# Row-half products, paired attention units and a reordered start and end in a three-layer kernel

## The chip, the cores and the metric

The kernel runs on one core of a Trainium2 chip. The core has five engines that run their own instruction streams side by side: TensorE (PE in the profile; PEld is its loading of weights), VectorE (DVE), ScalarE (ACT), GpSimd (POOL) and SyncE (SP), which here issues DMAs. They wait for each other by semaphores. SBUF is the on-chip memory of 128 partitions, PSUM the eight banks that TensorE writes its products to. The metric is the time of one execution on the device in microseconds (us), lower is better.

## The reference

One batch of 256 positions with 1024 features goes through two blocks. The first has a state-space (SSM) layer and a multi-head latent attention (MLA) layer; the second has sparse attention (NSA), a convolution branch, a feed-forward layer and a last gate (PLE). Everything is float32. What the change touches is in these lines:

```python
def ssd_mixer(...):                       # SSM layer, 32 heads of 64
    dt = softplus(dt_raw + dt_bias)
    a = dt * (-exp(a_log))
    ...
    seg = a_cum[..., :, None] - a_cum[..., None, :]      # in ssd_chunked
    decay_in = exp(where(causal, seg, -inf))
    cb = einsum('bctgn,bcsgn->bgcts', cc, bc)
    y_diag = einsum('bgcts,bgrcts,bcsgrp->bctgrp', cb, decay_in, xc)
    ...
    y = gated_group_rms_norm(y + d_skip * xs, z, norm_w, 8) @ out_w

def second_block(x, p, ...):
    z = rmsnorm(h, g_mix) @ w_in
    o_c, o_s, o_w = nsa_attention(...)    # 8 heads in 2 groups, width 64:
                                          # compressed, selected, window
    o = gates[0] * o_c + gates[1] * o_s + gates[2] * o_w
    y_a = o @ w_o_nsa
    y_b = silu(layernorm(conv31(...))) @ w_conv_out + b_conv_out
    h = h + (sigmoid(zm_a) * y_a + sigmoid(zm_b) * y_b) @ w_out
    ...                                   # feed-forward layer
    h = h + sigmoid(rmsnorm(h, g_ple) @ w_ple_gate) * (p @ w_ple)
    return rmsnorm(h, g_final)
```

## The kernel before

**Projections.** All weight matrices are cut into blocks of 128x128 and come from memory as 256 slabs of 8 blocks (128x1024, 512 KB), in the order in which they are used. SP loads a slab into a ring of six; ACT copies it to a rounded high part (`wh`, L1047), GpSimd subtracts to get the low part (`wl`, L533; the first two slabs are split by DVE, L1554), and PE multiplies each block three times, high by high (L581), low by high (L582) and high by low (L583), over 256 positions. A projection of eight blocks is 24 such matmuls, one of four blocks 12. Outputs go to three PSUM banks in turn (`PROJ_BANKS`); PE begins an output only when DVE or ACT has emptied the bank three outputs back.

**Order.** Each engine runs a list that is written out by hand; nothing is scheduled at run time. Small pieces of attention and norm work stand between the projections on PE, so that PE multiplies weights while DVE and ACT do the piece's elementwise part. These pieces have banks of their own: `PS_TR` (ps3), `PS_S` (ps4 and ps5), `PS_Y` (ps6) and `PS_M` (ps7).

**Start.** SP issues slab 0, the vector file (`vec`, all gains, biases and conv weights), x in four parts, slab 1, the constants, slab 2. PE runs 10 warm-up products, then the projection dt and the 32 convolution inputs xbc0 to xbc31. The first norm is applied late: products run on unscaled x, and DVE multiplies each output by the norm's factor (`late`, L1501) as it empties the bank (L1508). The dt steps (L1570 to L1572) are small DVE operations on 32 partitions in SBUF.

**SSM.** 16 pairs of heads. For pair j PE projects a gate tile, transposes x (L677), makes for each of two heads the decay logarithms (`decay`: one product of 128 rows by 384 columns, L686, of which only 64 rows carry data, and two products that add the causal mask, L689), and the outputs of the pair before (`head_out`, two heads in the two column halves, L708 and L709). Between them stand the group norm's sums (L618) and, in even iterations, its spread over partitions (`norm_spread`, L626), which waits for DVE's Newton iteration of the root (L1464 to L1469).

**NSA.** 16 units: 4 positions j in the group, 2 groups g, 2 types ty (selected, window). A unit is: scores in one bank of `PS_S` (`unit_scores`, L931; the keys `ksT` and `kwT` are kept per group with the other group's 64 rows zero) with the mask added (L934), maximum (DVE `nsa_max`, L1945 and L1946), exponentials (ACT `nprob`, L1343), scaling by gate over sum (DVE `nprob_scale`, L1957 to L1962), three transposes (PE, L944), a copy out of `PS_TR` (ACT `nprob_evac`, L1350) and the product with the values into one column half (PE `unit_accumulate`, L955 and L957). For each j there are also compressed scores (L914, L916), their weights (DVE `cmp_weights`, L1975 to L1981), a transpose (L962) and values (L967). Between the units stand 16 slots with a merge gate (eight blocks) or an output of the convolution branch (four blocks); the branch's layer norm (`n_ln`) has its sums after the first slot (L608).

**PLE and end.** For n from 0 to 7 PE projects the gate `pg{n}` and then the two-block product `pw{n}`; DVE and ACT make the sigmoid, the product and the addition, then the square for the last norm. After the last tile DVE sums, PE adds over partitions, DVE takes the root, PE spreads it, DVE scales the eight tiles (L1454) and SP stores them.

## Time and profile before

| | |
|---|---|
| median of 3 runs | 891.61 us (890.43 to 893.21) |
| profiled execution | 891.58 us, its span on the core 889.8 us |
| TensorE busy | 864.0 us, 97% of the span, 7027 matmul records |
| VectorE / ScalarE / GpSimd busy | 565.7 / 484.0 / 627.0 us |
| chain that ended last | TensorE 74%, VectorE 5%, GpSimd 4%, ScalarE 2% |
| DMA | 138.85 MB, mean 156 GB/s |

The time of an execution is a little longer than the span, which counts from the first instruction to the last. A matmul's recorded length is longer than the distance to the next one, because matmuls overlap in the engine; costs on PE are read from start to start. A row of a timeline with xN stands for N records in a row of one kind. In brackets stands the idle time ahead of a row and what ended it. TensorE has two clocks, 2.4 and 1.2 GHz; the granted clock is 1.00 or 0.50 in a window.

### The profile page before, as it was taken

The page shows a single profiled execution, that of the slowest core. Times are in us where ns is not written, and L with a number is a line of the kernel's source. Part 1 is how long each engine was busy: PE and PEld are TensorE (multiplying, and loading weights), DVE is VectorE, ACT ScalarE, POOL GpSimd, SP SyncE. Part 2 cuts the span into 40 slices and gives each one's busy share as a digit, 9 for nine tenths or more (in the row PEclk, how much of TensorE's full clock was granted, in tenths as well). Part 3 has the DMA queues.
Part 4 walks back from the last instruction along what each step waited for, and adds up shares of the span by engine and source line. Part 5 has one row for each costly group of instructions (what it writes and reads, how often), then busy time and mean ns, then how long its engine had stood idle before and what let it go on. Part 6 is the DMA issues. An engine that isn't in the chain of part 4 may idle for free.

```text
span 889.8 us, 18240 instructions
## 1 busy us (share of the span) xinstructions
PE 864.0 (97%) x7027; PEld 827.0 (93%) x7027; DVE 565.7 (64%) x1550; ACT 484.0 (54%) x919; POOL 627.0 (70%) x280
## 2 busy tenths in 40 slices
PE   7999999999999999999999999999999999999995
PEld 6999988889998899999999989888999999999994
DVE  5997757773243567677358997765556666641165
ACT  6654465664546456563755467665554444554351
POOL 3899755555997456473979798453777888889680
PEclk9999999999999999999999999999999999999997
DMA  8577633332775343443657576232565666667511
GB/s 318 183 214 218 187 116 96 96 95 51 217 226 152 116 143 105 134 119 96 184 172 213 166 207 205 87 120 71 167 169 173 190 180 186 183 191 220 181 48 48
DMA packets 38534, 138.85 MB, mean 156 GB/s; under 512 B 4272, under 2 KB 4272, under 8 KB 38448
## 3 DMA queue, kind: packets, MB, share of 16 engines
q1 hardware_dynamic: 38448, 137.69, 51.6%
q8 instruction: 56, 0.92, 0.4%
q14 instruction: 30, 0.25, 0.1%
HBM read 136.63 MB, written 1.05 MB: 155 GB/s over the span
## 4 chain that ended last, share of the span: by engine, by line
PE 74%; DVE 5%; POOL 4%; ACT 2%; issue 2%; DVEq 0%; ACTq 0%
PE ps L581 20%; PE ps L582 20%; PE ps L583 20%; POOL wl L533 4%; PE ps L931 2%; PE ps L802 1%; PE ps L626 1%; PE ps L955 1%; PE ps L608 1%; ACT wh L1047 1%; PE ps L826 1%; PE ps L798 1%; PE ps L708 1%; PE ps L775 1%; PE ps L944 1%
## 5 line engine op out<-in xcount | busy, mean ns | idle before, releaser
L533 POOL TENSOR_TENSOR wl<-raw,wh 128x1024 fp32r<-128x1024 f32 x254 | 611.4, 2434 | 221.7 <-ACT wh L1047 221.5
L581 PE MATMUL ps<-uh,wh 128*128 128x256 f32 x1248 | 353.8, 283 | 6.5 <-DVE ul L1544 2.7
L582 PE MATMUL ps<-ul,wh 128*128 128x256 f32 x1248 | 349.3, 280 | 0.0
L583 PE MATMUL ps<-uh,wl 128*128 128x256 f32 x1248 | 348.8, 279 | 0.0
L1047 ACT ACTIVATE wh<-raw 128x1024 fp32r<-128x1024 f32 x256 | 264.6, 1054 | 86.7 <-PE ps L583 83.2
L581 PEld LDWEIGHTS ps<-uh,wh 128*128 128x128 f32 x1248 | 235.0, 188 | 11.8 <-issue 3.3
L582 PEld LDWEIGHTS ps<-ul,wh 128*128 128x128 f32 x1248 | 235.1, 188 | 0.0
L583 PEld LDWEIGHTS ps<-uh,wl 128*128 128x128 f32 x1248 | 234.6, 188 | 0.0
L1702 DVE TENSOR_TENSOR h<-ps,h 128x256 f32<-128x256 f32 x32 | 13.6, 424 | 106.5 <-PE ps L583 106.3
L582 PE MATMUL ps<-ffl,wh 128*128 128x256 f32 x176 | 49.3, 280 | 0.0
L581 PE MATMUL ps<-ffh,wh 128*128 128x256 f32 x176 | 49.1, 279 | 0.0
L583 PE MATMUL ps<-ffh,wl 128*128 128x256 f32 x176 | 49.1, 279 | 0.0
L1609 DVE SCALAR_TENSOR_TENSOR ps<-cpad,vec,ps 128x256 f32<-128x256 f32 x120 | 48.7, 480 | 0.1
L1508 DVE TENSOR_TENSOR fraw<-ps,late 128x256 f32<-128x256 f32 x44 | 18.4, 421 | 38.6 <-PE ps L583 38.5
L1609 DVE SCALAR_TENSOR_TENSOR ps<-sraw,vec,ps 128x256 f32<-128x256 f32 x96 | 39.0, 479 | 0.0
L1609 DVE SCALAR_TENSOR_TENSOR ps<-fraw,vec,ps 128x256 f32<-128x256 f32 x88 | 38.1, 481 | 0.0
L581 PE MATMUL ps<-ogh,wh 128*128 128x256 f32 x128 | 36.1, 282 | 0.0
L581 PE MATMUL ps<-ynh,wh 128*128 128x256 f32 x128 | 36.1, 282 | 0.0
L583 PE MATMUL ps<-ynh,wl 128*128 128x256 f32 x128 | 35.8, 280 | 0.0
L583 PE MATMUL ps<-ogh,wl 128*128 128x256 f32 x128 | 35.8, 280 | 0.0
L582 PE MATMUL ps<-ogl,wh 128*128 128x256 f32 x128 | 35.7, 279 | 0.0
L582 PE MATMUL ps<-ynl,wh 128*128 128x256 f32 x128 | 35.7, 279 | 0.0
(359 smaller groups left out, 1761.1 us busy)
## 6 DMA issues: line engine op xcount, KB each, us to landing
raw<-slabs SPq DMA_DIRECT2D x256, 512.0 KB, 4.0
h<-x_fm SPq DMA_DIRECT2D x4, 256.0 KB, 6.4
out_fm<-outb SPq DMA_DIRECT2D x4, 256.0 KB, 2.2
cst<-shape_consts SPq DMA_DIRECT2D x1, 768.0 KB, 8.8
vec<-vectors SPq DMA_DIRECT2D x1, 303.5 KB, 3.9
pin<-p_fm SPq DMA_DIRECT2D x1, 256.0 KB, 5.5
```

What stands on the lines that cost most here:

```text
L533: nc.gpsimd.tensor_tensor(wl[:, s % PART_RING, :], raw[:, s % RAW_RING, :], wh[:, s % PART_RING, :].bitcast(f32), ALU.subtract).then_inc(s ...
L581: nc.tensor.matmul(res, w_h, a_h, start=first, stop=False)
L582: nc.tensor.matmul(res, w_h, a_l, start=False, stop=False)
L583: ins = nc.tensor.matmul(res, w_l, a_h, start=False, stop=last)
L608: ins = nc.tensor.matmul(PS_M[:, n.col + c:n.col + c + 1], src[:, b * P:(b + 1) * P], ones[:, 0:1], start=n.summed or k == g * per, stop=n ...
L626: ins = nc.tensor.matmul(n.rstd[:, b * P:(b + 1) * P], n.root[:, b:b + 1].broadcast_to([P, P]), ident, start=True, stop=True)
L708: nc.tensor.matmul(o[:, 0:T], xdt[:, j % 2, 0, e, :], m[:, 0:T], start=True, stop=False)
L931: nc.tensor.matmul(o[:, cols], nq[:, j, b * P:(b + 1) * P], key[:, g, 0:(b + 1) * P], start=b == 0, stop=False, skip_group_check=True)
L1047: nc.scalar.activation(wh[:, s % PART_RING, :], raw[:, s % RAW_RING, :], ACT.Copy)\
L1508: tt(dst, o[0:rows, 0:T], late[0:rows, :], ALU.mult).then_inc(sem("dve_evac"), 1)
L1609: return stt(dst, src, w, dst, ALU.mult, ALU.add)
L1702: tt(h[:, k, :], o[:, 0:T], h[:, k, :], ALU.add).then_inc(sem("dve_evac"), 1)
```

## The change

1. *Start.* SP loads the first two tiles of x and eight columns of the vector file first, then slab 0, the rest of x, slabs 1 to 3, the constants and the rest of the vector file, slab 4. ACT and DVE split x and the first slab in another order; 20 warm-up products in place of 10. The first five outputs use five banks, ps0, ps1, ps2, ps6 and ps3 (`FIRST_BANKS`, `bank_of`, `bank_left_by`), after that three in turn. The dt steps read and write the output's own bank; only two results go to SBUF.
2. *SSM.* The decays of two heads are made together (`decay_pair`): four masks, then two products of 64 rows each, one on rows 0 to 63 and one on rows 64 to 127; ACT makes a copy of the 64 rows of data for that (`decay_rows`). The head outputs stand ahead of the group norm's sums and spread; DVE makes the next decays ahead of the norm's tiles; the last pair's outputs come after seven blocks of the first output projection, not five.
3. *NSA.* Keys are kept in one 128-row tile for both groups. Units are ordered so that groups 0 and 1 of one j and type follow each other: `pair_scores` makes the scores of both in the two row halves and both banks, `pair_accumulate` the values of both in the two column halves. Four buffers hold scaled probabilities (`npn`). ACT copies the transposed blocks before it does merge gates; DVE does both maxima, both scalings and then the compressed weights. The layer norm's sums stand ahead of the first slot.
4. *PLE.* The products `pw` are one step behind the gates: pg0, pg1, the norm's spread, pw0, pg2, pw1 and so on.
5. *End.* PE finishes the sum of squares (the last tile's square is not added by DVE), runs nine warm-up products and spreads the root twice, the second time to `PS_TR`. ACT multiplies tiles 6 and 7 by the gain and copies the second spread, GpSimd multiplies these two tiles, DVE scales tiles 0 to 5. Stores go in the order of tiles 0, 2, 6, 4.

The core of the diff:

```diff
+FIRST_BANKS = [0, 1, 2, 6, 3]
+FINAL_DVE = 6
+WARM_END = 9
-WARM_UP = 10
+WARM_UP = 20
...
-            def decay(hd):
-                o = PS_S[hd % 2][:, 0:3 * P]
-                nc.tensor.matmul(o, sel[:, hd:hd + 1].broadcast_to([P, P]), acp[:], start=True, stop=False,
...
+            def decay_pair(hd):
+                for e in range(2):
+                    wait(pe, "decayed", hd + e - 1)
...
+                for e in range(2):
+                    r_ = slice(64 * e, 64 * e + 64)
+                    nc.tensor.matmul(PS_S[e][:, 0:3 * P], sel[r_, hd + e:hd + e + 1].broadcast_to([64, P]), acp[r_, :],
+                                     start=False, stop=True, skip_group_check=True).then_inc(sem("decay"), 1)
...
-            so_part(0, 0, SO_EARLY, [(5, last_pair)])
+            so_part(0, 0, SO_EARLY, [(7, last_pair)])
...
+            def pair_scores(p):
+                j, ty = divmod(p, 2)
...
+                wait(pe, "nprob_norm", 2 * p)
+                key = (ksT, kwT)[ty]
                 for b in range(TB):
                     cols = slice(0, P) if b == 0 else slice(P, 3 * P)
+                    for g in range(NSA_G):
+                        r_ = slice(64 * g, 64 * g + 64)
+                        nc.tensor.matmul(PS_S[g][:, cols], nq[r_, j, b * P:(b + 1) * P], key[r_, 0:(b + 1) * P],
...
             for x in range(NSA_UNITS):
-                j = x // 4
-                if x + 2 < NSA_UNITS:
-                    unit_scores(x + 2)
+                j, p = x // 4, x // 2
+                unit_transpose(x)
+                if x == 0:
+                    pe.wait_ge(sem("cmp_tr_read"), 1)
+                    norm_sum(n_ln)
...
                 elif x % 4 == 1 and j:
                     cmp_transpose(j)
-                if x + 1 < 16:
-                    unit_transpose(x + 1)
-                unit_accumulate(x)
+                if x % 2:
+                    pair_accumulate(p)
+                    if p + 2 < NSA_UNITS // 2:
+                        pair_scores(p + 2)
...
+            for _ in range(WARM_END):
+                nc.tensor.matmul(PS_TR[:, 0:P], ones[:], ones[:], start=True, stop=True)
...
+            ts(sp[H, 0, :], step_in, v("dt_bias", 0, SSM_H), None, ALU.add)
+            link(ts(step_neg, step_in, v("dt_bias", 0, SSM_H), -1.0, ALU.add, ALU.mult))
```

Where instructions now stand. On PE, in an even iteration of the SSM pairs (`acp` and `sel` are the decay product's data and selector, `root` the group norm's root, `mb` and `xdt` the head output's inputs), before:

```order
L686 MATMUL ps4<-acp_56,sel_57 128x384 [waits decayed]
L689 MATMUL ps4<-ident_b,mask_s 128x128 x2
L686 MATMUL ps5<-acp_56,sel_57 128x384 [waits decayed]
L689 MATMUL ps5<-ident_b,mask_s 128x128 x2
L626 MATMUL ps7<-cst,root 128x128 [waits norm_root]
L626 MATMUL ps7<-cst,root 128x128
L708 MATMUL ps6<-mb_69,xdt_64 64x256 [waits gated,xdt,decayed]
```

and after:

```order
L716 MATMUL ps<-ident_b,mask_s 128x128 x4
L720 MATMUL ps<-acp,sel 128x384 x2
L738 MATMUL ps<-mb,xdt 64x256
L739 MATMUL ps<-mb,xdt 64x128
L738 MATMUL ps<-mb,xdt 64x256
L739 MATMUL ps<-mb,xdt 64x128
L655 MATMUL ps<-cst,root 128x128 x2
```

Masks come first and serve both heads, the two products are side by side, and the spread of the root (now L655) stands behind the head outputs (L738, L739).

On PE, around the first compressed values and after a slot (`npn` and `npT` are probabilities before and after the transpose, `vsw` the values, `nq` queries, `cpn` the compressed weights), before, from the transposes of a unit's last neighbour to the scores of the next unit in that bank:

```order
L944 MATMUL ps<-cst,npn 128x128 x3
L955 MATMUL ps<-npT,vsw 64x256
L957 MATMUL ps<-npT,vsw 64x128
L967 MATMUL ps<-cpT,vc 128x128 x2
L931 MATMUL ps<-ksT,nq 128x128
L934 MATMUL ps<-mask_n,ident_b 128x128
L931 MATMUL ps<-ksT,nq 128x256
L934 MATMUL ps<-mask_n,ident_b 128x128
```

and after, with the compressed transpose of unit 5 (L995):

```order
L995 MATMUL ps<-cst,cpn 128x128
L988 MATMUL ps<-npT,vsw 64x256 x2
L988 MATMUL ps<-npT,vsw 64x128 x2
L961 MATMUL ps<-ksT,nq 128x128 x2
L961 MATMUL ps<-ksT,nq 128x256 x2
L965 MATMUL ps<-mask_n,ident_b 128x128 x4
L975 MATMUL ps<-cst,npn 128x128 x3
```

Values (L988) and scores (L961) of two units now stand together, once in two units, and the compressed transpose stands right ahead of them.

On DVE, for the second position's compressed weights (`nnm` maxima, `nrr` scaling factors), before:

```order
L1945 TENSOR_REDUCE nnm_109<-ps4 128x1 [waits nscore]
L1946 TENSOR_REDUCE nnm_109<-ps4 128x1
L1975 TENSOR_TENSOR cpn_114<-ps7,cst 128x128 [waits cmp_tr,cmp_exp]
L1976 TENSOR_REDUCE ps7<-cpn_114 128x4 [waits dve_chain]
L1977 TENSOR_SCALAR ps7<-ps7 128x4 [waits dve_chain]
L1978 RECIPROCAL ps7<-ps7 128x4 [waits dve_chain]
L1980 TENSOR_TENSOR ps7<-ps7,gates_102 128x4 [waits dve_chain]
L1981 TENSOR_TENSOR cpn_114<-cpn_114,ps7 128x128 [waits dve_chain]
L1957 RECIPROCAL ps4<-nrs_110 128x2 [waits nprob]
L1959 TENSOR_TENSOR nrr_111<-ps4,gates_102 128x2 [waits dve_chain]
L1961 TENSOR_SCALAR npn_128<-ps4,nrr_111 128x128 [waits nprob_tr,dve_chain]
L1962 TENSOR_SCALAR npn_128<-ps4,nrr_111 128x256
```

and after, for the third position (the second has the same order):

```order
L2004 TENSOR_REDUCE nnm_109<-ps5 128x1 [waits nscore]
L2005 TENSOR_REDUCE nnm_109<-ps5 128x1
L2016 RECIPROCAL ps4<-nrs_110 128x2 [waits nprob]
L2018 TENSOR_TENSOR nrr_111<-ps4,gates_102 128x2 [waits dve_chain]
L2020 TENSOR_SCALAR npn_128<-ps4,nrr_111 128x128 [waits nprob_tr,dve_chain]
L2021 TENSOR_SCALAR npn_128<-ps4,nrr_111 128x256
L2016 RECIPROCAL ps5<-nrs_110 128x2 [waits nprob]
L2018 TENSOR_TENSOR nrr_111<-ps5,gates_102 128x2 [waits dve_chain]
L2020 TENSOR_SCALAR npn_128<-ps5,nrr_111 128x128 [waits nprob_tr,dve_chain]
L2021 TENSOR_SCALAR npn_128<-ps5,nrr_111 128x256
L2034 TENSOR_TENSOR cpn_114<-ps7,cst 128x128 [waits cmp_tr,cmp_exp]
L2035 TENSOR_REDUCE ps7<-cpn_114 128x4 [waits dve_chain]
```

The weights (`cpn`, now from L2034) stood ahead of one scaling and stand behind two.

## Rows read from the trace of the kernel before

**Rows 1.** The page's first part: busy us (share of the span) x instructions

```profile
PE 864.0 (97%) x7027; PEld 827.0 (93%) x7027; DVE 565.7 (64%) x1550; ACT 484.0 (54%) x919; POOL 627.0 (70%) x280
```

**Rows 2.** Windows: stretch, its us, each engine's busy us (records), granted clock, DMA

```profile
0.00:6.00 6.00, 4.64 (x20) 4.34 (x20) 0.75 (x3) 2.34 (x2) 0.20 (x4) 1.00 0.65 203
6.00:9.40 3.40, 1.00 (x6) 0.81 (x6) 2.02 (x5) 1.92 (x5) 0.00 (x0) 1.00 0.98 366
9.40:12.80 3.40, 3.35 (x16) 3.28 (x16) 2.41 (x7) 3.40 (x9) 0.00 (x0) 0.50 1.01 419
541.58:624.20 82.62, 82.62 (x616) 71.96 (x615) 54.27 (x189) 52.16 (x145) 40.74 (x18) 1.00 0.37 111
```

**Rows 3.** What TensorE waits for: engine line <- releaser: us in total, times, longest

```profile
PE ps L626 <- DVE root L1469: 5.3, 8, 2.5
...
PE ps L708 <- DVE gb L1684: 0.5, 1, 0.5
```

**Rows 4.** Timeline of PE, start: start us, us, engine line operation [idle <-releaser]

```profile
13.76 0.39 PE L581 MATMUL ps<-uh,wh 128*128 128x256 f32 x1 [0.34 <-DVE wl L1554]
...
22.30 0.38 PE L581 MATMUL ps<-uh,wh 128*128 128x256 f32 x1 [0.96 <-DVE sp L1508]
...
25.87 0.38 PE L581 MATMUL ps<-uh,wh 128*128 128x256 f32 x1 [0.48 <-DVE sraw L1508]
```

**Rows 5.** Timeline of VectorE, the dt steps

```profile
22.65 2.38 DVE L1571 TENSOR_SCALAR sp<-sp 32x256 f32<-32x256 f32 x1
```

**Rows 6.** Timeline of PE, one odd iteration of the SSM pairs

```profile
178.55 0.42 PE L686 MATMUL ps<-acp,sel 128*128 128x384 f32 x1
178.81 0.28 PE L689 MATMUL ps<-ident_b,mask_s 128*128 128x128 bf16 x2
...
179.30 0.56 PE L618 MATMUL ps<-ones,sq 128*128 128x1 f32 x4
179.78 0.66 PE L708 MATMUL ps<-mb,xdt 128*64 128x256 f32 x4
...
180.59 0.39 PE L581 MATMUL ps<-uh,wh 128*128 128x256 f32 x1
```

**Rows 7.** Timeline of PE, MLA: products with 64-row halves (L798)

```profile
343.70 0.49 PE L815 MATMUL ps<-cst,pn 128*128 128x128 f32 x3
344.12 0.93 PE L798 MATMUL ps<-kr,qr 64*128 64x128 f32 x8
344.98 0.71 PE L802 MATMUL ps<-kn,qn 128*128 128x128 f32 x3
```

**Rows 8.** Timeline of PE, one NSA unit: values, scores, next projection

```profile
582.49 0.65 PE L955 MATMUL ps<-npT,vsw 128*64 128x256 f32 x2
...
583.28 0.49 PE L931 MATMUL ps<-ksT,nq 128*128 128x128 f32 x2
...
584.18 0.37 PE L581 MATMUL ps<-cnh,wh 128*128 128x256 f32 x1
```

**Rows 9.** Timeline of VectorE, NSA: weights, scaling, maximum, take; a wait

```profile
546.47 0.29 DVE L1975 TENSOR_TENSOR cpn<-ps,cst 128x128 f32<-128x128 f32 x1 [0.16 <-ACT ps L1354]
...
547.96 0.17 DVE L1957 RECIPROCAL ps<-nrs 128x2 f32<-128x2 f32 x1
...
549.02 0.28 DVE L1945 TENSOR_REDUCE nnm<-ps 128x1 f32<-128x128 f32 x1
...
549.59 0.42 DVE L1508 TENSOR_TENSOR gm<-ps,late 128x256 f32<-128x256 f32 x1
...
584.26 0.17 DVE L1957 RECIPROCAL ps<-nrs 128x2 f32<-128x2 f32 x1 [2.15 <-ACT ps L1343]
```

**Rows 10.** Timeline of ScalarE, the layer norm's squares

```profile
553.39 1.34 ACT L1060 ACTIVATE sq<-ccv 128x256 f32<-128x256 f32 x4 [1.70 <-DVE ccv L1921]
```

**Rows 11.** Timelines at the end: PE's spread in PLE, VectorE's last outputs

```profile
851.68 0.71 PE L626 MATMUL ps<-cst,root 128*128 128x128 f32 x4 [1.32 <-DVE root L1469]
...
883.99 3.22 DVE L1454 SCALAR_TENSOR_TENSOR outb<-h,vec,ps 128x256 f32<-128x256 f32 x8 [1.32 <-PE ps L626]
```

More of the change, by code:

```diff
@@ L156, in weight_jobs @@
         add(f"fd{n}", "w_down_2", n * P + r(P), "dve")
-    for n in range(KD):
-        add(f"pg{n}", "w_ple_gate_2", n * P + r(P), "dve")
-        add(f"pw{n}", "w_ple_2", n * P + r(P), "dve")
+    for n in range(KD + 1):
+        if n < KD:
+            add(f"pg{n}", "w_ple_gate_2", n * P + r(P), "dve")
+        if n:
+            add(f"pw{n - 1}", "w_ple_2", (n - 1) * P + r(P), "dve")
     return jobs
@@ L545, in _ @@
                                 .then_inc(sem("norm_lo"), 1)
+            pool.wait_ge(sem("final_copy"), 1)
+            for k in range(FINAL_DVE, KD):
+                pool.wait_ge(sem("final_gain"), k - FINAL_DVE + 1)
+                nc.gpsimd.tensor_tensor(outb[:, k, :], outb[:, k, :], late[:], ALU.mult).then_inc(sem("final_rest"), 1)
         @block.tensor
@@ L559, in project_part @@
                 for o in range(j.out, j.out + j.n_out):
-                    if o >= PROJ_BANKS and k0 == 0:
-                        who, n = freed[o - PROJ_BANKS]
+                    if bank_left_by(o) is not None and k0 == 0:
+                        who, n = freed[bank_left_by(o)]
                         wait(pe, f"{who}_evac", n)
-                outs = [psum[(j.out + t) % PROJ_BANKS] for t in range(j.n_out)]
+                outs = [psum[bank_of(j.out + t)] for t in range(j.n_out)]
                 n_cols = j.wide * P
@@ L1014, in _ @@
                 project(f"fd{n}", tile_of(ffh), tile_of(ffl), (lambda k: wait(pe, "ff_lo", k + 1)) if n == 0 else None)
-            for n in range(KD):
-                project(f"pg{n}", u, u_lo, parts_then_sum(n_ple) if n == 0 else None)
-                project(f"pw{n}", tile_of(ph), tile_of(pl), (lambda k: wait(pe, "p_lo", 1)) if n == 0 else None)
-                if n == 0:
+            for n in range(KD + 1):
+                if n < KD:
+                    project(f"pg{n}", u, u_lo, parts_then_sum(n_ple) if n == 0 else None)
+                if n == 1:
                     norm_spread(n_ple)
-            norm(n_fin2)
+                if n:
+                    project(f"pw{n - 1}", tile_of(ph), tile_of(pl), (lambda k: wait(pe, "p_lo", 1)) if n == 1 else None)
+            pe.wait_ge(sem("sq_added"), n_fin2.a0 + KD - 2)
+            wait(pe, "norm_sq", n_fin2.t0 + KD)
+            for b in range(TB):
+                c = slice(b * P, (b + 1) * P)
+                nc.tensor.matmul(PS_M[:, b:b + 1], n_fin2.sum[:, c], ones[:, 0:1], start=True, stop=False)
+                ins = nc.tensor.matmul(PS_M[:, b:b + 1], n_fin2.sqb(KD - 1)[:, c], ones[:, 0:1], start=False, stop=True)
+            ins.then_inc(sem("norm_sum"), 1)
+            for _ in range(WARM_END):
+                nc.tensor.matmul(PS_TR[:, 0:P], ones[:], ones[:], start=True, stop=True)
+            norm_spread(n_fin2)
+            for b in range(TB):
+                ins = nc.tensor.matmul(PS_TR[:, b * P:(b + 1) * P], root[:, b:b + 1].broadcast_to([P, P]), ident,
+                                       start=True, stop=True)
+            ins.then_inc(sem("final_spread"), 1)
         @block.scalar
```

316 lines of the change are left out of this document (165 added, 151 removed).

## The prediction

> **What bounds the kernel now.** I read the page's busy times first, then windows by stage, then the list of what TensorE (PE) waits for, then timelines of the places that the diff touches. PE is busy for 864.0 of 889.8 us [rows 1], so two things can save time: the 25.8 us in which PE stands still, and PE work that is slower than it has to be. The windows show both [rows 2]. In the first 13 us PE is nearly empty for one stretch (1.00 of 3.40 us busy) and runs at a granted clock of 0.50, the lower of its two levels, in the next. In the sparse-attention (NSA) stage it is busy for 82.62 of 82.62 us while VectorE (DVE) has 54.27 and ScalarE (ACT) 52.16. At the end PE waits again, 2.5 for the last root [rows 3]. So in NSA only shorter PE work gains, until DVE or ACT become the limit; at the two ends only shorter chains between engines gain. The profiled run took 891.58 us, the median of the runs is 891.61, so I subtract from 891.6.
>
> **Start.** The fourth convolution output starts at 25.87 [rows 4]. What holds it is DVE: PE waits for its copies out of the three banks (0.96 and 0.48 [rows 4]), and one small TENSOR_SCALAR of the dt steps, 32x256, took 2.38 [rows 5]. The change gives the first five outputs five banks, so none of the four waits for an evacuation, and moves the dt steps to PSUM. What is left is the second slab's split. Its load now stands behind 2.0 MB (x, two slabs) where it stood behind 2.3 MB; at the 419 GB/s of rows 2 that is 0.7 sooner, and ACT and DVE have less ahead of it. The second output started at 13.76 [rows 4]; I put it at 12.4 to 13.0. An output takes 25.87 - 22.30 less the 0.48 of waiting and the last matmul's 0.28, 2.8. Three of them, and 0.5 to 0.7 each for the norm's sum and spread (a spread is 0.71 in rows 11), put the fourth at 22.0 to 22.6, 3.3 to 3.9 sooner. The constants and most of the vector file move behind slab 3, past three slab loads on SP's queue; at 419 GB/s the 4.6 MB up to slab 4 are in by about 13, before anything at 22 wants them. Against it: after the first output PE idles up to 1.9 for the second slab, and a stretch with PE busy for a third of its time is what came before the low clock in rows 2. In the low stretch 16 matmuls took 3.35, 0.21 each; half of it, 1.7, is lost. DVE also has five outputs to empty in place of three and catches up slowly. I take **3.0** (2.2 to 4.2).
>
> **SSM decays.** Two heads now take 0.75 (178.55 to 179.30 [rows 6]): two full-height products of 0.26 each (178.55 to 178.81) and four mask matmuls, so 0.22 for the masks. After: four masks, then two 64-row products. That 64-row halves run side by side is shown in another place, the rotary products: 8 records in four pairs take 0.86 [rows 7]; and two 64-column head outputs, 8 records, take 0.81 (179.78 to 180.59 [rows 6]). So a pair costs one product, 0.26. Entering halves costs something: the three transposes ahead of the rotary products take 0.42 (343.70 to 344.12 [rows 7]), where three of 0.105 (half of 0.21) would be 0.32, so 0.1. The head outputs, halves by columns already, follow directly, so I count one change more per pair: 0.58 in all, 0.17 saved, 16 pairs, **2.7**. Bounds: no price for the change, 0.48, 4.3; halves one after the other, 0.84, -1.5.
>
> The Trainium skill, page "TensorEngine Tiling (Array Packing)", section Key Properties, says that changing the tiling mode drains TensorE. It speaks against this part; the trace has the 0.1 of rows 7 for it. By a drain as long as the single matmul at 584.18 [rows 8], 0.37, the 16 changes would cost 4.3 more and this term would be below zero.
>
> **SSM waits.** PE waited 5.3 in 8 waits for a norm's root [rows 3], of which the last norm has 2.5 [rows 3] and the PLE norm 1.32 [rows 11]; six in the SSM make 1.5. The head outputs (0.81) now stand ahead of these waits of 0.2 to 0.3, and DVE makes the next decays ahead of the norm's tiles, for which nothing on PE is due soon. Gain **1.5** (1.0 to 1.5). The last pair waits 0.5 for a gate [rows 3] and moves two blocks (0.7) later: **0.5**. SSM in all **4.7** (1 to 6).
>
> **NSA, work removed.** Per unit before: values 0.79 (582.49 to 583.28), scores 0.90 (583.28 to 584.18) [rows 8]. Two groups side by side: values 0.81 for both (the form of the head outputs [rows 6]); scores 0.86 [rows 7], four masks 0.22 and a change 0.1, 1.18. Eight pairs: 8 x (1.58 - 0.81) = 6.2 and 8 x (1.80 - 1.18) = 5.0, and 8 x 0.1 for a change that falls away where scores follow values: **12.0**. Four memsets and two half-height copies on DVE go too; DVE idles in this stage, so they count nothing.
>
> **NSA, waits added.** The stage has no idle time because work covers every wait. Three covers go. (a) The layer norm's sum now stands ahead of the first slot, not behind its 2.8. ACT waited 1.70 for DVE's centring before the squares, which last 1.34 [rows 10]; together 3.0, and PE has 1.18 of scores, 0.42 of transposes and the sum's own first matmuls in between: 1.2. Everything later on PE stands behind it. (b) The compressed weights (1.49, 546.47 to 547.96) now stand on DVE behind two maxima (0.57 each), the wait for the exponentials (2.15) and two scalings (1.06 each) [rows 9]: from a pair's scores 1.14 + 2.15 + 2.12 + 1.49 = 6.9. PE awaits them at units 5, 9 and 13. In between it has values of 0.5, six transposes (0.84) and two slots, of 2.8 and 1.4 (units 5, 13) or 1.4 twice: 5.5, 4.1, 5.5. At unit 5 DVE is 2.1 later by five operations of 0.42 [rows 9] of the convolution branch. Waits 3.5, 2.8, 1.4. (c) Such waits beside small matmuls can bring the low clock: one fall, 1.7. Sum 1.2 + 7.7 + 1.7 = 10.6. Copying the transposed blocks ahead of the gates on ACT keeps the values themselves from waiting. Net **1.4**. Bounds: only (a) left, 10.8; two falls more and every chain 1 us longer, -5.
>
> **PLE and end.** The root wait of 1.32 [rows 11] has a second gate projection (2.8) ahead of it now; 0.2 may be left for the first gate's bank, which leaves only after the spread: **1.1** (0.5 to 1.3). At the end DVE loses the last addition of squares (0.5 with its hand-over) and scales 6 tiles, not 8 (3.22 for 8 [rows 11], so 0.8), while ACT and GpSimd make the other two: 1.3. Against it stand 9 warm matmuls, 18 records, where 10 were 20 records in 4.64 [rows 2]: at that pace 4.2, against 2.5 of root chain [rows 3], so 1.7 of delay; at twice that pace none. I take **0.5** (-0.4 to 1.3).
>
> **Sum.** 3.0 + 4.7 + 1.4 + 1.1 + 0.5 = 10.7, so **880.9 us**.
>
> **Rivals.** (1) *The NSA chains stay hidden.* DVE's 54 and ACT's 52 of 82.62 leave room, and four probability buffers let scalings run ahead of the transposes. NSA then gives 10.8, not 1.4: 871.5. Against it: the scores of a pair wait for the scaling of the pair before, in the same two banks. (2) *More low-clock stretches, longer chains.* The start gives 2.2, SSM 3.2, NSA -2, PLE 0.8, the end -0.4: 3.8, so 887.8. For it: rows 2 show how little it takes, and shorter PE work with the same DVE work leaves more holes. (3) *The halves do not pay*, one after the other or with a drain at each change, and the change doesn't do what it says: SSM -1.5 + 2.0, the 12.0 of NSA gone but most of its new waits covered again, about -3, the rest as above: 3.0 + 0.5 - 3 + 1.6 = 2.1, 889.5. Rows 6 and 7 speak against it. (4) *Slower:* the NSA pair becomes a ring, from scores over maxima, exponentials and scalings back to the scores in the same two banks, with DVE operations held up as in rows 5. A pair takes 82.62 / 8 = 10.3 now; the other parts bring 9.3, so it decides from (82.6 + 9.3) / 8 = 11.5 a pair. The ring is 1.2 + 1.14 + 2.15 + 2.12 = 6.6, about 9 with weights and takes; one operation of 2.38 in each pair would bring it there, and at 12.0 the time is 891.6 - 9.3 + 13.4 = 895.7.
>
> **How the numbers follow.** 0.3% (2.7 us) is about what a measurement of this kernel can tell from no change. Forecast (876 to 884) 0.44; rival 1 (868 to 876) 0.18; rival 2 (884 to 889) 0.28; rival 3 0.06; rival 4 0.04. The range 870 to 887 leaves out rivals 3 and 4, the best end of rival 1 and the far end of rival 2. Faster by over 0.3%, under 888.9: 0.44 + 0.18 + 0.27 = 0.89; within 0.3%: 0.07; slower 0.04.
>
> **What would show it.** Start: fourth convolution output at 22.0 to 22.6, dt steps under 0.5. SSM: no wait for root, 0.58 from the first mask to the head outputs. NSA: values of two groups 0.81, scores 1.2 a pair, the stage at 81, waits at the compressed transposes of units 5, 9 and 13 and at the layer norm's sum. PLE: no wait over 0.5. End: the warm matmuls within the root chain. The forecast is wrong if halves do not start together (rival 3), if the NSA stage is under 74 (rival 1), or if more than two stretches of it show the low clock (rival 2).

## The result, and the profile after

The changed kernel takes 888.14 us, median of 7 runs (884.15 to 889.69), against 891.92 for the kernel before, median of 7 (890.43 to 893.21). The medians differ by 3.8 us, 0.4%. The ratio of all the runs is put at 0.9939, with a 95% interval of 0.9921 to 0.9957, faster by 0.6%. The seven runs fall into two groups, three at 884.2 to 885.4 and four at 888.1 to 889.7, and the median lies in the upper one. The prediction was 880.9 us with a range of 870 to 887, so the sign was right, the gain by the medians was a third of what was forecast, and the time lies outside the range by 1.1 us. The profiled execution is the median run itself, 888.14 us, with a span of 886.4.

The span cut into stages, at the first matmul of the operation named (the last stage from the last matmul of the last projection to the end):

| stage, and where it begins | before | after | change | forecast |
|---|---|---|---|---|
| start and convolution inputs (0) | 108.62 | 105.19 | -3.43 | -3.0 |
| SSM pairs (first transpose of x) | 88.96 | 85.61 | -3.35 | -4.2 |
| SSM output, MLA, inputs of the second block | 343.89 | 344.18 | +0.29 | -0.5 |
| NSA (the transpose ahead of the first compressed scores) | 82.49 | 86.46 | **+3.97** | **-1.4** |
| merge, w_out, feed-forward | 222.23 | 222.23 | 0.00 | 0 |
| PLE | 30.75 | 29.62 | -1.13 | -1.1 |
| end | 12.85 | 13.06 | +0.21 | -0.5 |
| sum | 889.8 | 886.4 | -3.4 | -10.7 |

The 4.7 that was forecast for the SSM is divided in the table: its last term, 0.5 for the last pair, belongs to the outputs that stand in the first output projection. Start and PLE came out nearly as forecast. The NSA stage went the other way and accounts for 5.4 of the missing 7.3, the SSM pairs for 0.85, the stretch behind them for 0.8, the end for 0.7; the start gave 0.4 more.

The first part of the page after, which answers to [rows 1]:

```profile
PE 859.8 (97%) x7073; PEld 825.8 (93%) x7073; DVE 561.0 (63%) x1541; ACT 486.5 (55%) x923; POOL 628.4 (71%) x282
```

TensorE is busy 4.2 us less, which is more than the whole gain of 3.4 in the span; 26.6 us of idle time are left, where 25.8 were before. Where it went shows in the windows of the NSA stage, first the whole stage, then parts of it (columns as in [rows 2]: length, busy time and records of PE, PEld, DVE, ACT and POOL, granted clock, DMA share and GB/s; a clock between 0.50 and 1.00 is the mean of a window that has both levels; the windows of a whole stage begin and end about 0.1 late):

```profile
535.08:621.54 86.46, 76.21 (x615) 66.92 (x614) 54.79 (x189) 51.75 (x145) 39.51 (x18) 0.92 0.35 104
545.20:548.60 3.40, 2.60 (x24) 2.35 (x23) 2.02 (x5) 2.38 (x8) 1.20 (x1) 1.00 0.59 171
548.60:552.00 3.40, 3.40 (x22) 3.40 (x22) 2.69 (x19) 3.40 (x11) 2.32 (x1) 0.67 0.18 75
...
572.40:575.80 3.40, 1.94 (x15) 1.76 (x15) 2.59 (x10) 3.40 (x12) 1.94 (x1) 1.00 0.00 0
575.80:579.20 3.40, 0.85 (x3) 0.48 (x5) 2.59 (x11) 1.43 (x4) 2.78 (x2) 0.68 0.51 146
579.20:582.60 3.40, 3.40 (x22) 2.19 (x19) 0.83 (x3) 0.49 (x2) 0.00 (x0) 0.50 0.58 165
592.80:596.20 3.40, 1.73 (x15) 1.52 (x13) 2.52 (x11) 2.96 (x11) 3.13 (x2) 1.00 0.01 2
596.20:599.60 3.40, 2.20 (x13) 1.32 (x15) 1.79 (x7) 0.28 (x1) 1.61 (x1) 0.70 0.82 195
```

The fourth row of [rows 2] had 82.62 of 82.62 busy at clock 1.00. Now TensorE is busy for 76.21 of 86.46, so 10.25 are idle, and the mean clock is 0.92. (The window in [rows 2] runs 0.24 into the next stage; the stage itself was 82.49, all of it busy.) Three stretches have the low clock. Ahead of each TensorE had stood still: 0.80 of 3.40 idle before the first, 1.46 and 2.55 in a row before the second, 1.67 before the third. What it waited for (us in total, times, longest):

```profile
PE ps L995 <- DVE cpn L2040: 7.8, 3, 3.4
...
PE ps L975 <- ACT npT L1400: 1.7, 1, 1.7
...
PE ps L637 <- ACT sq L1108: 0.8, 1, 0.8
```

The compressed weights (`cpn`) make 7.8 of it, at units 5, 9 and 13. Where nothing waits, a pair looks like this on PE (values of two units, scores of two, masks, next transposes):

```profile
556.85 0.87 PE L988 MATMUL ps<-npT,vsw 128*64 128x256 f32 x8
557.65 0.93 PE L961 MATMUL ps<-ksT,nq 64*128 64x128 f32 x8
558.51 0.40 PE L965 MATMUL ps<-mask_n,ident_b 128*128 128x128 bf16 x4
558.74 0.50 PE L975 MATMUL ps<-cst,npn 128*128 128x128 f32 x3
```

Values 0.80 and scores with masks 1.09 for both groups, where [rows 8] had 0.79 and 0.90 for one. The same pair behind the wait at unit 5, at the low clock:

```profile
578.35 0.48 PE L995 MATMUL ps<-cst,cpn 128*128 128x128 f32 x1 [3.43 <-DVE cpn L2040]
...
580.24 1.65 PE L961 MATMUL ps<-ksT,nq 64*128 64x128 f32 x8
581.82 0.61 PE L965 MATMUL ps<-mask_n,ident_b 128*128 128x128 bf16 x4
582.22 0.85 PE L975 MATMUL ps<-cst,npn 128*128 128x128 f32 x3
```

Scores and masks take 1.98 here (580.24 to 582.22), not 1.09.

At the start, the second output and the fourth convolution output on PE (answering to [rows 4]):

```profile
13.18 0.38 PE L610 MATMUL ps<-uh,wh 128*128 128x256 f32 x1 [1.29 <-DVE wl L1612]
...
22.66 0.28 PE L610 MATMUL ps<-uh,wh 128*128 128x256 f32 x1
```

13.18 was 13.76, 22.66 was 25.87. The dt steps on DVE, answering to [rows 5]:

```profile
20.94 0.47 DVE L1631 TENSOR_SCALAR sp<-ps,vec 32x256 f32<-32x256 f32 x1
21.34 0.47 DVE L1632 TENSOR_SCALAR ps<-ps,vec 32x256 f32<-32x256 f32 x1
```

Both now take 0.47; before, the second took 2.38. The SSM's decays of a pair, from the transposes of x to the head outputs, answering to [rows 6]:

```profile
172.69 0.38 PE L706 MATMUL ps<-cst,xs 128*128 128x128 f32 x2
172.91 0.39 PE L716 MATMUL ps<-ident_b,mask_s 128*128 128x128 bf16 x4
173.23 0.44 PE L720 MATMUL ps<-acp,sel 64*128 64x384 f32 x2
173.60 0.66 PE L738 MATMUL ps<-mb,xdt 128*64 128x256 f32 x4
```

The four masks start 0.32 ahead of the 64-row products, and those hold PE for 0.37. The end on PE, warm products and the first spread:

```profile
876.38 3.24 PE L1065 MATMUL ps<-ones 128*128 128x128 f32 x18
879.40 1.06 PE L655 MATMUL ps<-cst,root 128*128 128x128 f32 x4
```

The 18 records run into the low clock: 3.24 long and 3.02 to the spread, while the root is ready on DVE at 878.96, 0.44 ahead of the spread.

### The profile page after: what moved, and what is told of

Its sections match the earlier page's. It is cut to its first block, busy times and chain, and to the rows that moved or that the text cites. A ratio compares the mean times of both kernels' runs of the same rounds, so it can differ in the third digit from the quotient of the medians.

```text
span 886.4 us, 18328 instructions
## 1 busy us (share of the span) xinstructions
PE 859.8 (97%) x7073; PEld 825.8 (93%) x7073; DVE 561.0 (63%) x1541; ACT 486.5 (55%) x923; POOL 628.4 (71%) x282
## 4 chain that ended last, share of the span: by engine, by line
PE 74%; DVE 5%; POOL 4%; ACT 3%; issue 2%; POOLq 0%; ACTq 0%; DVEq 0%
PE ps L610 20%; PE ps L612 20%; PE ps L611 20%; POOL wl L556 4%; PE ps L830 1%; ACT wh L1095 1%; PE ps L738 1%; PE ps L637 1%; PE ps L655 1%; PE ps L988 1%; PE ps L961 1%; PE ps L854 1%; PE ps L826 1%; PE ps L803 1%; PE ps L720 1%
```

## Experiments

Ratios are to the kernel before, run on the same chip in turn. Stages are named as in the table above. One profile was taken of each kernel, so a stage's time is that of one execution. How much that can differ shows in the NSA stage, the same code in five of the kernels: it took 86.46 in the changed kernel, 86.31 with decays one head at a time, 87.96 with three banks, 84.01 without warm products and 83.88 with the SSM order undone. The shortest and the longest as one window:

```profile
538.92:622.80 83.88, 73.52 (x615) 64.67 (x614) 54.77 (x189) 51.81 (x145) 39.60 (x18) 0.96 0.35 107
537.83:625.79 87.96, 77.69 (x615) 68.35 (x614) 54.87 (x189) 51.86 (x145) 39.53 (x18) 0.90 0.33 102
```

The idle time is the same, 10.36 and 10.27 (10.24 to 10.27 in the other three). What differs is TensorE's busy time for the same 615 records, and it is longer where the granted clock is lower.

**The NSA rewrite undone.** The sparse-attention stage as before, all else as changed.

```diff
-            def pair_scores(p): ...            # and pair_accumulate, npn[4], one key tile
+            def unit_scores(x): ...            # unit_accumulate, npn[2], keys per group
-            # ScalarE and VectorE loops by pairs
+            # ScalarE and VectorE loops by units
```

> The changed kernel with the sparse-attention (NSA) stage as it was before (units one by one, old key tiles, old orders on ScalarE and VectorE); start, SSM, PLE and end stay changed. Theory: the pairs shorten TensorE's work by 12 us but lose 10.2 to waits and about 5.8 to low-clock stretches, so the stage as a whole costs 4.0 (86.6 against 82.6 us). Then this kernel takes about 884.1 us, its stage is 82.6 +- 0.4 with the granted clock at 1.00 throughout and no idle time. Rival: the stage is longer because of what comes ahead of it (loads, splits), not because of the pairs; then it stays at 86 or more here and the time at 888.

Measured: 884.18 us (883.37 to 887.8, 4 runs), ratio 0.9928 (0.9904 to 0.9953). The stage as one window:

```profile
534.21:616.69 82.48, 82.48 (x615) 71.82 (x614) 54.25 (x189) 52.17 (x145) 40.54 (x18) 1.00 0.37 110
```

82.48 long, all of it busy, at full clock. So the rewrite as it stands makes the stage 4.0 us longer in the changed kernel's profile (1.4 to 5.5 in the five executions), and nothing ahead of it does. The medians, 884.18 and 888.14, differ by 4.0 too, but on two chips; the two ratios have overlapping intervals, so by the runs alone the two kernels are not told apart. The rest of the change is worth 7.5 by the medians (891.66, the median before on this chip, less 884.18).

**Only the order on VectorE.** One edit in the changed kernel:

```diff
+                if p % 2 == 0 and j:
+                    cmp_weights(j)
                 for y in range(x + 2, min(x + 4, NSA_UNITS)):
                     nprob_scale(y)
-                if p % 2 == 0 and j:
-                    cmp_weights(j)
```

> The changed kernel with one edit on VectorE: the compressed weights stand ahead of the two scalings, not behind them. Theory: the waits at units 5, 9 and 13 (3.43, 2.87, 1.47) shrink by the two scalings, 2.1 each, to 1.3, 0.8 and 0; without holes of 3 us the clock stays up in two of the three low stretches, which gives back another 3 to 4. Time 879 to 881. Rival A: the weights wait for ScalarE's compressed exponentials or for the unit's own exponentials all the same, and the waits stay within 0.5 of now: 887 to 888. Rival B: the scalings, now 1.5 later, hold the transposes and scores instead: 885 to 888, with new waits at the transposes.

Measured: 880.61 us (876.64 to 884.22, 4 runs), ratio 0.9873 (0.9839 to 0.9908). The profiled execution was the fastest of them. Its stage:

```profile
534.96:610.95 75.99, 70.77 (x615) 62.87 (x614) 54.16 (x189) 51.48 (x145) 39.29 (x18) 1.00 0.39 118
```

76.0, in place of 86.46, with the clock at 1.00 all through. Busy time of the same 615 records is 70.77. That splits the stage of the changed kernel: 70.77 of work, 76.21 - 70.77 = 5.4 by which the low clock stretches it, and 10.25 of waits. The intervals of the two kernels' ratios do not overlap. What waits are left at unit 5:

```profile
571.32 0.52 PE L975 MATMUL ps<-cst,npn 128*128 128x128 f32 x3 [1.67 <-ACT npT L1400]
...
573.84 0.33 PE L995 MATMUL ps<-cst,cpn 128*128 128x128 f32 x1 [0.59 <-DVE cpn L2040]
575.11 0.87 PE L988 MATMUL ps<-npT,vsw 128*64 128x256 f32 x8 [0.94 <-ACT npT L1400]
```

The wait for the weights shrank from 3.43 to 0.59. Those at units 9 and 13 are gone. The one ahead of the transposes (1.67) stayed, and three for a copied block (0.94 here, 0.99 and 0.24 later) came up ahead of the values; with the 0.80 ahead of the layer norm's sums that makes 5.2. Rival B was right in kind, though its waits stand at the values and not at the transposes, and its price is small. In the other three runs the mean granted clock was 0.991 to 0.996, against 0.998 in the profiled one, and their times are 3 to 8 us longer. They have no profile, so whether their clock fell in this stage is not shown.

**The clock by itself.** Products that nobody reads, in the waits of the changed kernel (shown for the compressed transposes):

```diff
             def cmp_transpose(j):
+                fill((0, 13, 11, 5)[j], 4 * j + 2)   # j > 0; ones by ones, bank of the next output
                 wait(pe, "cmp_prob", j + 1)
...
+                    fill(3, 0)                       # ahead of norm_sum(n_ln)
...
+                if x == 5:
+                    fill(6, 5)                       # ahead of unit_transpose(5)
```

> The changed kernel with products nobody reads put into TensorE's five waits of the NSA stage (3 ahead of the layer norm's sums, 6 ahead of unit 5's transposes, 13, 11 and 5 ahead of the compressed transposes of units 5, 9 and 13; each is two records of 0.107 at full clock, so they fit the waits), in the bank of the next output. The waits' causes stay. Theory: the holes bring the low clock and the low clock costs about 4 to 6 of the 86.6; with TensorE busy through the waits the granted clock stays 1.00, the stage takes 81 to 83 and the time is 883 to 884.5. Rival: the low clock only stretches work that would wait anyway; then the stage stays at 86 and the time at 888.

Measured: 884.65 us (882.48 to 885.25, 4 runs), ratio 0.9915 (0.9899 to 0.9932). The stage, then two stretches at the layer norm's sums and two around unit 5:

```profile
536.67:618.97 82.30, 80.45 (x691) 72.85 (x690) 54.52 (x189) 51.70 (x145) 39.49 (x18) 0.98 0.36 109
550.20:553.60 3.40, 3.40 (x22) 3.40 (x22) 2.70 (x19) 3.40 (x11) 2.33 (x1) 0.68 0.16 65
553.60:557.00 3.40, 3.40 (x26) 3.40 (x26) 1.66 (x6) 1.36 (x4) 2.42 (x2) 0.82 0.48 159
573.50:576.90 3.40, 2.98 (x26) 2.82 (x26) 2.21 (x9) 3.40 (x13) 1.56 (x1) 1.00 0.00 0
576.90:580.30 3.40, 2.88 (x25) 2.56 (x25) 2.97 (x12) 1.46 (x3) 3.17 (x2) 1.00 0.38 118
```

The stage takes 82.30, as the theory has it, though no chain is shorter. That is 4.2 less than in the changed kernel, and 1.6 to 5.7 less than in the five executions with the same chains; 70.77 of work and 10.25 of waits without any low clock would make 81.0. Around unit 5 the clock stays at 1.00. One low stretch is left behind the layer norm's sums (0.68 and 0.82), although the fills left only 0.13 of the wait there; in two of the five executions the whole 0.80 was waited at this place and no low stretch followed. So that wait alone does not decide it, and what does stays open. The median gained less than the stage, and the interval of the ratio just overlaps that of the changed kernel. In this profile the stages ahead of NSA were 1.6 longer, with a wait in MLA 2.2 longer that has to do with neither (below).

**Layer norm's sums behind the first slot again**, together with the weights ahead of the scalings.

```diff
                 unit_transpose(x)
-                if x == 0:
-                    pe.wait_ge(sem("cmp_tr_read"), 1)
-                    norm_sum(n_ln)
...
+                if x == 0:
+                    pe.wait_ge(sem("cmp_tr_read"), 1)
+                    norm_sum(n_ln)
-                if x == 1:
+                elif x == 1:
                     norm_spread(n_ln)
```

> The edit of the run before that one (compressed weights ahead of the scalings) and one more: the layer norm's sums stand behind the first slot again, as before the change. Theory: the wait of 0.80 ahead of the sums goes, and with it the first low stretch (548.6 to 553, which costs about 1.7): 2 to 2.5 less than with the weights alone, 877 to 879. Rival: the sums themselves, 16 records of one column, are what precedes the low clock, wait or no wait; then the stretch stays and only 0.8 is gained.

Measured: 878.65 us (876.37 to 880.63, 4 runs), ratio 0.9852 (0.9829 to 0.9875), faster than the kernel before and than the changed one. The median is 2.0 under that of the weights alone, as expected, but the intervals overlap, and the stage in the two profiles is 75.69 against 76.00. The waits:

```profile
PE ps L854 <- ACT pT L1276: 2.5, 1, 2.5
PE ps L975 <- ACT npT L1400: 2.4, 1, 2.4
PE ps L988 <- ACT npT L1400: 2.2, 3, 1.0
```

The 0.8 ahead of the sums is gone, and the wait at unit 5's transposes grew from 1.7 to 2.4: the same copy of a transposed block is due at the same time, and TensorE only arrives there sooner. What the sums' place is worth in time is not settled by this; the medians would allow 2, the stages 0.3.

**Decays one head at a time**, with all the new orders.

```diff
-                decay_pair(2 * j + 2)
+                decay(2 * j + 2)       # 128 rows by 384 columns, then two masks
+                decay(2 * j + 3)
```

> The changed kernel with the decays of one head at a time again (one product of 128 rows and two masks per head); all orders stay changed. Read in the trace from the first transpose of x in the SSM pairs to the first block of their output projection, 85.6 us in the changed kernel. What the prediction had (0.17 saved per pair): 88.3. Theory after the trace, in which a pair takes 0.69 and not 0.58 because leaving the row halves costs 0.10 as entering them does: 86.6 to 86.9. The median within the noise of the changed kernel, 887 to 890.

Measured: 887.9 us (4 runs), ratio 0.9958 (0.9940 to 0.9977). The SSM stage is 86.07, so the pairing of the decays saves 0.46, less than even the reading of the trace gave. One iteration's decays, to the head outputs:

```profile
172.87 0.38 PE L706 MATMUL ps<-cst,xs 128*128 128x128 f32 x2
173.01 0.42 PE L715 MATMUL ps<-acp,sel 128*128 128x384 f32 x1
173.27 0.28 PE L718 MATMUL ps<-ident_b,mask_s 128*128 128x128 bf16 x2
...
173.84 0.66 PE L737 MATMUL ps<-mb,xdt 128*64 128x256 f32 x4
```

0.97 from the transposes to the head outputs (172.87 to 173.84); with pairs it is 0.91 (172.69 to 173.60, above). The product that is saved is 0.26. Three things eat most of it. The full-height product starts 0.14 behind the start of two transposes, that is, beside the second of them, while masks behind transposes start 0.22 behind it: 0.08. Going from masks into the 64-row halves adds 0.09 (0.149 from the last mask's start, where one mask follows another at 0.056). The way out of them into the 64-column halves adds 0.11, but going there from full-height masks costs 0.09 here as well, so that makes little difference. About 0.07 an iteration is left, 1.1 in all; 0.2 of it goes at the very first pair of decays, and the projections between, the same code in both, came out 0.45 longer in the profile with pairs.

**Three banks for the first outputs.**

```diff
-FIRST_BANKS = [0, 1, 2, 6, 3]
+FIRST_BANKS = [0, 1, 2]
```

> The changed kernel with three banks for the first outputs too; load order, split order and dt steps in PSUM stay. The fourth convolution output starts at about 22.7 in the changed kernel, 25.87 before. Theory: banks and shorter dt steps share the gain, and with three banks the third output waits for dt's evacuation and the fourth for the first's: 24.2 to 25.2. Rival: loads and splits made the gain alone, then it stays within 0.3 of 22.7.

Measured: 892.08 us (9 runs), ratio 0.9989 (0.9970 to 1.0008). The first stage takes 107.94, 2.75 more. The third convolution output waits as expected:

```profile
22.47 0.39 PE L610 MATMUL ps<-uh,wh 128*128 128x256 f32 x1 [2.32 <-DVE sp L1633]
```

The fourth starts at 25.41, a little later than expected and close to the 25.87 of before. So of the 3.43 that the start gained, the five banks make 2.75; loads, split order and dt steps in PSUM the other 0.7. The rival falls.

**No warm products at the end.**

```diff
-WARM_END = 9
+WARM_END = 0
```

> The changed kernel without the nine warm products at the end. From the last projection's last matmul to the end of the span the changed kernel took 13.1 in its profile (warm products at the low clock, 3.24) and 12.1 in a profile where they ran at the full clock (2.25); before it was 12.85. Theory: the warm products gain about 0.7 where they hold the clock and lose 0.4 where they do not, so without them 12.5 to 12.9 with both spreads at the low clock. Rival: they only cost; then 12.1 or less.

Measured: 887.08 us (9 runs), ratio 0.9945 (0.9917 to 0.9973); end 12.99 us. That is neither: nearly as long as with warm products at the low clock (13.06 to 13.15 in seven profiles). Where the warm products ran at the full clock the end took 12.14 to 12.17 (three profiles, the run with the weights first among them), with the spread

```profile
868.43 0.71 PE L655 MATMUL ps<-cst,root 128*128 128x128 f32 x4 [0.39 <-DVE root L1526]
```

0.71 long in place of 1.06. So, against one profile without them, they gain 0.8 when the clock holds through them and lose up to 0.2 when it does not.

**The SSM order undone**, decays in pairs.

```diff
                 decay_pair(2 * j + 2)
-                head_out(2 * j)
-                head_out(2 * j + 1)
                 if j % 2 and j >= 3: ...
                     group_sum((j - 3) // 2)
                 if j % 2 == 0 and j >= 4:
                     norm_spread(n_grp[(j - 4) // 2])
+                head_out(2 * j)
+                head_out(2 * j + 1)
...                                             # VectorE
-                decayed(2 * j + 2); decayed(2 * j + 3)
                 norm_tiles(n_grp[(j - 4) // 2])
+                decayed(2 * j + 2); decayed(2 * j + 3)
```

> The changed kernel with the SSM order as before: TensorE's norm sums and spread ahead of the head outputs, VectorE's norm tiles ahead of the next decays. Decays stay in pairs. Theory: the six waits for the root come back, 0.2 to 0.3 each, and the stretch from the first transpose of x to the output projection grows from 85.6 by 1.2 to 1.8. Rival: the shorter decays or VectorE's order cover them; then it grows by less than 0.5.

Measured: 893.16 us (9 runs), ratio 1.0011 (0.9990 to 1.0031). The SSM stage is 90.27, 4.66 more, three times what was expected, and longer than before the change (88.96). An even iteration:

```profile
181.30 0.44 PE L720 MATMUL ps<-acp,sel 64*128 64x384 f32 x2
182.13 0.71 PE L655 MATMUL ps<-cst,root 128*128 128x128 f32 x4 [0.39 <-DVE root L1526]
182.77 0.66 PE L738 MATMUL ps<-mb,xdt 128*64 128x256 f32 x4
```

The root's wait is 0.39 (six of them make 2.5). Behind a wait the spread takes 0.64 to the head outputs, where it takes 0.47 in the new order: 1.0 in six. And the path changes tile shape once more, from 64 rows to the full array and then to 64 columns, 0.07 an iteration. With the two kernels above this makes a table of four, one profile each: old decays and old order 88.96, paired decays in the old order 90.27, new order with single decays 86.07, both 85.61. The order carries the gain; in the old order the pairs lose 1.3.

**ScalarE's copies ahead of the compressed exponentials**, on top of the kernel with the weights and sums moved.

```diff
                 nprob_evac(x)
+                if p and p % 2 == 0:
+                    cmp_exp(j)
+                if p and x - 1 in GATES_BETWEEN:
+                    merge_gate_by_tanh(GATES_BETWEEN[x - 1])
...
-                if p % 2 and j + 1 < NSA_J:
-                    cmp_exp(j + 1)
...
-                if x + 1 in GATES_BETWEEN:
-                    merge_gate_by_tanh(GATES_BETWEEN[x + 1])
```

> The kernel of e4 (compressed weights ahead of the scalings, layer norm's sums behind the first slot) with another order on ScalarE at the end of each pair: the copy of the finished values and the next pair's first transposed block now stand ahead of the compressed exponentials and of the second merge gate. In e4 TensorE waited 2.44 ahead of unit 5's transposes because that copy stood behind an exponential that waited for VectorE. Theory: this wait goes and the weights come about 1 us later after it, so the NSA stage, 75.7 in e4, gets to 73.5 to 75, without a hole of more than 1.5 us, and the median to 875 to 878 with less spread than e4 (876.4 to 880.6). Rival: the wait only moves to the compressed transpose of unit 5, and stage and time stay within 0.5 of e4.

Measured: 881.68 us against 893.57 on this chip (5 and 9 runs), ratio 0.9863 (0.9839 to 0.9886); the stage 80.27. The theory fell. The rival was right that the wait only moves, but not that the stage stays: it is 4.6 longer than without this edit. The wait ahead of unit 5's transposes is gone, and stands at the compressed transpose and at the values.

```profile
571.07 0.52 PE L975 MATMUL ps<-cst,npn 128*128 128x128 f32 x3
...
574.60 0.33 PE L995 MATMUL ps<-cst,cpn 128*128 128x128 f32 x1 [1.59 <-DVE cpn L2040]
576.68 1.55 PE L988 MATMUL ps<-npT,vsw 128*64 128x256 f32 x8 [1.75 <-ACT npT L1400]
```

Two holes of 1.6 and 1.75 follow within 2 us of each other, and the low clock is back there (values 1.55 long, not 0.87).

**Holes filled in the kernel with weights and sums moved.**

```diff
+                if j == 1:             # in cmp_transpose(j)
+                    fill(2, 6)
...
+                if x == 5:
+                    fill(9, 5)         # ahead of unit_transpose(5)
...
+                    if x in (5, 9):
+                        fill(4, x + 1) # ahead of pair_accumulate
```

> The kernel of e4 with products nobody reads in the four holes that its NSA stage has left (9 ahead of unit 5's transposes, 2 ahead of the compressed transpose and 4 ahead of the values of units 5 and 9; 0.21 each at full clock). No chain becomes shorter. Theory: e4's runs spread over 4 us (876.4 to 880.6, granted clock 0.993 to 0.998) because these holes bring the low clock in some executions; with the holes filled its stage is 75.7 to 76.5 in every run, the ratio to the kernel before 0.981 to 0.984 (e4: 0.9852) and the spread under 2.5 us. Rival: e4's spread comes from elsewhere (the 2.5 us wait for the last MLA head's probabilities, the end), and ratio and spread stay as they are.

Measured: 879.88 us against 893.47 (5 and 9 runs), ratio 0.9834 (0.9811 to 0.9858), the lowest ratio here; the stage 75.79. The ratio is as expected, though its interval overlaps that of the kernel without fills. The spread (877.42 to 880.89) is not: 3.5, where it was 4.3 without fills. The profile has full clock in all of NSA, but the 2.5 wait in MLA, a low stretch behind it, and the low clock at the end. That speaks for the rival, that most of the spread comes from elsewhere; how much the holes in NSA bring is not settled.

## Why the prediction was right or wrong

**The step that failed** is the last of "NSA, waits added": (c), one fall of the clock, 1.7. The work removed was forecast at 12.0; by the busy time at full clock it is 82.49 - 70.77 = 11.7. The waits (a) and (b) were forecast at 8.9; the trace has 10.25. Of them the three for the compressed weights, put at 3.5, 2.8 and 1.4, came to 3.4, 2.9 and 1.5, and the layer norm's at 0.8 for 1.2; what was missed is 1.67 ahead of unit 5's transposes, where ScalarE's copy of a block stands behind the finished values' copy, a merge gate and an exponential, an order that the prediction had looked at only for the values. But the clock fell in three stretches, not in one, and cost 5.4, not 1.7. Work, waits and clock together give 82.49 - 11.7 + 10.25 + 5.4 = 86.4. With the weights ahead of the scalings the stage is 76.0, 7.9 below the shortest of the five executions without that edit, and the time is lower too, clear of the noise: that VectorE's order made most of the loss is shown, not only argued. That the clock has a share of its own, the five executions show, with the same waits and 2.8 to 6.9 more than 70.77 of busy time, and the filled waits (82.30) agree. So 5.4 is one execution's size, but in none of the five was it as small as 1.7.

Why this step: the prediction said in its second rival that shorter work with the same chains leaves more holes, priced that rival at 887.8 with 0.28, and let the range end at 887.0, inside it. 888.14 is that rival, and the trace has the sign that the prediction named for it, more than two low stretches in NSA. In the sum, each wait should have carried a low stretch as a price that can come with it, instead of one for all. The seven runs agree with this from outside: their mean granted clock falls from 0.996 to 0.987 as the time rises from 884.2 to 889.7.

**SSM.** 4.7 forecast; 3.35 came in the pairs' stage, and of the 0.5 for the last pair 0.2 (its wait is 0.29, where it was 0.48). The mis-sized term is the decays: 2.7 forecast, 0.46 measured. The prediction counted one change of tile shape more per pair at 0.1, and that was about right. What it left out is the start, since the product that begins beside the transposes was lost (0.08 of the 0.17 a pair), and that little of what is left arrives in the stage. The order, in turn, was undervalued: 1.5 forecast, 86.07 against 88.96 measured, 2.9. The six waits make 1.5 of that, as forecast; without their waits the six iterations that had them are shorter by another 1.4, the six others that have sums longer by 0.4, and the projections between make the rest. With pairs the order is worth 4.66. The rule of the Trainium skill that the prediction set beside this term (page "TensorEngine Tiling (Array Packing)", section Key Properties: changing the tiling mode drains TensorE) pointed the right way. The trace puts its price here at 0.09 to 0.11 a change, not at a whole matmul.

**Start.** 3.0 forecast, 3.43 measured. The second output came at 13.18, 0.2 later than what was put down, the fourth at 22.66, 0.06 later; the clock did not fall although PE idled 1.29, so the reserve for it was not needed. That the banks carry most of it (2.75) is shown by the three banks.

**PLE.** 1.1 forecast, 1.13 measured. **End.** 0.5 forecast, -0.2 in the profile of the changed kernel, +0.7 in three profiles where the clock held through the warm products: both lie in the range that was given, -0.4 to 1.3, and which of them comes depends on the clock.

**Rivals.** That the halves do not pay is refuted for NSA (values 0.80, scores 1.09 for two) and nearly true for the decays, of whose 2.7 only 0.46 came. That the NSA chains stay hidden did not happen, but one edit on VectorE's order brings 6.5 of its 10.8 (82.49 to 76.00). The slower rival, a ring through the score banks, did not decide: no wait of the scores for the scalings appears in the list.

## What to carry to other kernels

When a stage has no idle time, shortening its work by 12 us leaves waits that must be listed one by one, and a hole can be paid twice, once as a wait and once as matmuls at half clock behind it (10.25 and 5.4 here, the second between 2.8 and 6.9 from one execution to the next); the first thing to check is whether the operation that is awaited first also stands first on the engine that makes it. An order that puts work that is ready ahead of a wait was worth more here than the halving of the operations themselves (2.9 against 0.46). Filling a wait with products nobody reads keeps the wait and takes the clock's part away, so it helps to tell the two apart; where the same code differs by 4 us between executions, one profile of it gives the direction and not the size.

## What the runs showed of the hardware that was not expected

Every change of tile shape in the SSM rows costs about the same, 0.09 to 0.11: from masks into 64-row halves 0.149 from start to start, where masks follow each other at 0.056; from 64-row halves into 64-column halves 0.37 behind a pair of products, where one full-height product takes 0.26; and from full-height masks into 64-column halves 0.149 again.

Four of the eleven profiles of changed kernels and variants have a wait of 2.5 us at MLA's last head (0.3 in the others). In the kernel with weights and sums moved, VectorE and GpSimd did at that point:

```profile
399.24 2.97 DVE L1830 TENSOR_TENSOR ogl<-ogt,ogh 128x256 fp32r<-128x256 f32 x2
402.14 2.57 DVE L1865 SCALAR_TENSOR_TENSOR mzb<-mze,mzb 128x256 f32<-128x256 f32 x1
```

```profile
399.54 4.88 POOL L556 TENSOR_TENSOR wl<-raw,wh 128x1024 fp32r<-128x1024 f32 x2 [4.58 <-ACT wh L1095]
```

A pair of VectorE operations that takes 0.75 elsewhere and one that takes 0.42 lasted 2.97 and 2.57, while GpSimd made two splits of 2.44 one after the other. The Trainium skill, page "SBUF — State Buffer", section "SBUF: two separate sides", says that VectorE and GpSimd share a pair of ports, and that of a GpSimd operation that reads SBUF and a VectorE operation with two inputs in SBUF, as these are, whichever starts first holds the pair for its whole instruction. The lengths here agree with that. In the changed kernel, at the same place and without the long wait, the second operation lasted 2.62 too, but the pair took 0.75. Which VectorE operation meets a split differs between executions, and it may be one source of the spread that is left between runs; that is not shown.
